# A sixth place for weight chunks, gate weights loaded in the mixing stage, and key and value weights loaded during the prefix

### Which function is being tuned?

```python
h = rms_norm(x, norm_mix_g[i])
proj = h @ w_in[i]
q, k, v, z, xbc, dt_raw, g_att, g_ssm = jnp.split(proj, offsets, axis=-1)
o_att = window_attention(q, k, v, ...) @ w_o_attn[i]
o_ssm = ssd_mixer(z, xbc, dt_raw, ...) @ w_o_ssm[i]
mixed = jax.nn.sigmoid(g_att) * o_att + jax.nn.sigmoid(g_ssm) * o_ssm
x = x + (mixed @ w_out[i]).astype(x.dtype)
x = x + peer(rms_norm(x, norm_ffn_g[i]), w_peer_q[i], peer_sub_keys[i], peer_u[i], peer_v[i])
ple_gate = jax.nn.sigmoid(rms_norm(x, norm_ple_g[i]) @ w_ple_gate[i])
x = x + ((p[i] @ w_ple[i]) * ple_gate).astype(x.dtype)
```

### Which lines change?

- `Stream` has six places. Four are as before; the fifth (`stream.fifth`) lies in the mixing stage's memory; the sixth lies over row slots 4 and 5 of the experts' ring and takes chunk 19 alone. `PLACE_OF` names the place of each chunk: chunks 1 to 18 go round the first five, chunks 20 to 24 take places 1, fifth, 2, 3, 0. A load waits for the use of the last chunk that lay in its place, five earlier for most, six earlier for chunks 20 to 24.
- Chunk 0, keys and values, has places of its own in the prefix's memory, and is loaded in three DMAs behind weight tile 10. `later_sums` has one buffer instead of two, and `from_state` lies over two of the `work` tiles.
- At the end of the prefix SP loads chunks 1 to 4 instead of 0 to 3. Chunk 5 waits for the end of the scan (`states_added`).
- The gate chunks 23 and 24 are loaded by the mixing stage's loop, behind the query chunks.
- The own rows of x and the embedding weights wait for output 11 as before, but no more for chunk 15; they count on one semaphore with the experts' inputs. Chunk 19 waits for the last `sum_up`.
- The gather into slot 4 waits for the queries of heads 0 and 1.
- Further moves of memory: `gates[0]` over `x_t`, `ple` over the embedding weights, `gated` ahead of the stages and used for the squares too; the zeroing of `prob` comes later in VectorE's order.
- The room for descriptors of GpSimd's DMAs is 8192 bytes of each partition instead of the default 16384.

```diff
@@ Stream
-    PLACES = 4
+    PLACES, FIFTH, SIXTH = 4, 4, 5
+
+    PLACE_OF = (None,) + (4 * (2, 3, 0, 1, FIFTH))[:18] + (SIXTH, 1, FIFTH, 2, 3, 0)
...
+    def occupants(self, c):
+
+        return [b for b in range(c) if self.PLACE_OF[b] == self.PLACE_OF[c]]
 
     def place(self, c):
 
-        return self.places[:, (c + self.PLACES // 2) % self.PLACES, :, :]
+        if self.PLACE_OF[c] == self.SIXTH:
+            return self.sixth
+        return self.fifth if self.PLACE_OF[c] == self.FIFTH else self.places[:, self.PLACE_OF[c], :, :]
...
     def wait(self, engine, c):
-        engine.wait_ge(self.arrived[c % self.PLACES], 16 * (c // self.PLACES + 1))
+        engine.wait_ge(self.arrived[self.PLACE_OF[c]], 16 * (len(self.occupants(c)) + 1))
@@ prefix_stage
-        later_sums = square[:, :, :].rearrange("p b (h t) -> p b h t", h=HEADS_PER_GROUP)
+        later_sums = square[:, 0, :].rearrange("p (h t) -> p h t", h=HEADS_PER_GROUP)
...
+        kv_weights = [kv_apart[:, k, :] for k in range(KD - 3)] + [square[:, 1, at:at + HALF] for at in (0, HALF)]
+        kv_weights.append(kv_last)
@@ prefix_stage, sync
                 load(n)
+                if n == X_AT + 2:
+
+                    sp.wait_ge(dt_turned, 1)
+                    rows, end = a["w_stream"][0:P, :], (KD - 3) * HALF
+                    sp.dma_start(flat(kv_apart[:]), rows[:, 0:end]).then_inc(kv_in, 16)
+                    sp.dma_start(square[:, 1, :], rows[:, end:end + T]).then_inc(kv_in, 16)
+                    sp.dma_start(kv_weights[KD - 1], rows[:, end + T:]).then_inc(kv_in, 16)
 
             sp.wait_ge(rest_used, 1)
-            for c in range(stream.PLACES):
-                if c == stream.PLACES // 2:
+            for c in range(1, stream.PLACES + 1):
+                if c == 1 + stream.PLACES // 2:
                     sp.wait_ge(product, CONV_TILES)
                 stream.load(sp, a["w_stream"], c)
@@ prefix_stage, gpsimd
             for g in range(GROUPS):
-                if g >= 2:
-                    pool.wait_ge(segments_read, 2 * (g - 1))
+                if g >= 1:
+                    pool.wait_ge(segments_read, 2 * g)
@@ prefix_stage, tensor
                 pe.wait_ge(evacuated, CONV_TILES - 1)
-                stream.wait(pe, 0)
+                pe.wait_ge(kv_in, 48)
@@ ExpertInputs
-    def load_embedding(self, engine, a):
+    def load_last(self, engine, a, x_own):
+        engine.dma_start(x_own[:], a["x_own"]).then_inc(self.arrived, 16)
         engine.dma_start(flat(self.w_ple), a["w_ple"]).then_inc(self.arrived, 16)
@@ mix_stage, sync
-            for c in range(stream.PLACES, GATE_CHUNK):
-                wait_used(sp, c - stream.PLACES)
+            for c in range(stream.PLACES + 1, GATE_CHUNK + 2):
+                if stream.occupants(c):
+                    wait_used(sp, stream.occupants(c)[-1])
+                if c == stream.PLACES + 1:
+                    sp.wait_ge(states_added, GROUPS)
                 if c == QUERY_CHUNK:
 
                     sp.wait_ge(product, made(BY_ACT - 1))
-                    sp.dma_start(x_own[:], a["x_own"]).then_inc(x_own_in, 16)
-                    experts.load_embedding(sp, a)
+                    experts.load_last(sp, a, x_own)
+
+                    sp.wait_ge(summed_up, KV_HEADS)
                 stream.load(sp, a["w_stream"], c)
@@ mix_stage, vector
-            dve.memset(prob[:, :, :, 0:HALO], 0.0).then_inc(zeroed, 1)
...
                 gate_y(g)
+            link(dve.memset(prob[:, :, :, 0:HALO], 0.0))
             tops(0)
@@ peer_stage
+        OF_QUERIES = range(4, 6)
+        stream.sixth = flat(rows[:, OF_QUERIES[0]:OF_QUERIES[-1] + 1, :]).rearrange("p (k n) -> p k n", n=HALF)
@@ peer_stage, sync
-            for c in (GATE_CHUNK, GATE_CHUNK + 1):
-
-                sp.wait_ge(queried, 2 * (c - stream.PLACES - QUERY_CHUNK) + 2)
-                stream.load(sp, a["w_stream"], c)
@@ peer_stage, gpsimd
+                if slot == OF_QUERIES[0]:
+
+                    pool.wait_ge(queried, 2)
@@ build_program
-    nc = bass.Bass("TRN2", target_bir_lowering=False)
+    nc = bass.Bass("TRN2", target_bir_lowering=False, dynamic_dma_scratch_size=8192)
```

More of the change, by code:

```diff
@@ L231, in prefix_stage @@
         dt = sb("dt", [P, BLOCKS, SSM_HEADS])
-        work = [sb(f"work{k}", [P, BLOCKS, SSM_HEADS]) for k in range(4)]
+        work_place = sb("work", [P, 4, BLOCKS, SSM_HEADS])
+        work = [work_place[:, k, :, :] for k in range(4)]
+        from_state = work_place[:, 0:2, :, :].rearrange("p a b c -> p (a b c)")
         step = sb("step", [P, BLOCKS, SSM_HEADS])
@@ L246, in prefix_stage @@
         a_in = [sem(f"a_in{b}") for b in range(DEPTH)]
-        sums_in = [sem(f"sums_in{b}") for b in two]
+        sums_in, kv_in = sem("sums_in"), sem("kv_in")
         (gain_in, small_in, wdt_in, taps_in, high, low, product, evacuated, convolved, silued, turned, b_kept, skipped,
@@ L664, in segment_decays @@
                     head = HEADS_PER_GROUP * g + h
-                    ins = act.activation(decay[:, g % 2, h, :], later_sums[:, g % 2, h, :], ACT.Exp, bias=neg_own[:, head:head + 1])
+                    ins = act.activation(decay[:, g % 2, h, :], later_sums[:, h, :], ACT.Exp, bias=neg_own[:, head:head + 1])
                     if h % 4 == 3:
@@ L933, in load @@
             engine.dma_start(dst[:], source).then_inc(self.arrived, 16)
-        self.all = 16 * (len(loads) + 1)
-    def load_embedding(self, engine, a):
+        self.all = 16 * (len(loads) + 2)
+    def load_last(self, engine, a, x_own):
+        engine.dma_start(x_own[:], a["x_own"]).then_inc(self.arrived, 16)
         engine.dma_start(flat(self.w_ple), a["w_ple"]).then_inc(self.arrived, 16)
@@ L976, in mix_stage @@
         attended_hi, attended_lo = (sb(what, [P, Q_TILES, P], F32R) for what in ("attended_hi", "attended_lo"))
-        prob = sb("prob", [P, 2, 4, 2 * P])
         top, neg_top, sink_gap, sink_exp, denom, inverse = (
             sb(what, [P, 2, 4]) for what in ("top", "neg_top", "sink_gap", "sink_exp", "denom", "inverse"))
-        gates = sb("gates", [P, 2, D])
-        y_mean, y_root, y_aux = (sb(what, [P, GROUPS]) for what in ("y_mean", "y_root", "y_aux"))
+        gates = (flat(x_t[:, :, :]), sb("gates", [P, D]))
+        y_norm = sb("y_norm", [P, 3, GROUPS])
+        y_mean, y_root, y_aux = (y_norm[:, n, :] for n in range(3))
         y_gain = sb("y_gain", [P, X_TILES])
@@ L990, in mix_stage @@
         x_own = sb("x_own", [P, D])
+        with nc.sbuf_tensor("mix_fifth_rest", [P, KD, HALF], F32R) as fifth_rest:
+            stream.fifth_rest = fifth_rest[:]
+        stream.fifth = sb("fifth", [P, KD, HALF])
         s_acc = ps("s_acc", [P, 4, 2 * P])
@@ L1793, in scalar @@
                 act.wait_ge(x1_made, half + 1)
[L1794 removed]
+                square_half(gated, x1, half, x1_squares).then_inc(x1_squared, 1)
             act.wait_ge(inverted, 1)
```

66 lines of the change are left out of this document (33 added, 33 removed).

### What did one profiled run look like?

One profiled execution on the slowest core, in us unless ns is written; L12 is line 12 of the kernel. 1 busy time (PEld: TensorE's weight loads), 2 busy tenths in 40 slices (PEclk: granted clock), 3 DMA queues, 4 the chain that ended last, 5 costly groups with the idle time before them and its releaser, 6 DMA issues.

```text
span 914.4 us, 10159 instructions; the slowest of 8 cores (906.0 to 914.4 us)
## 1 busy us (share of the span) xinstructions
PE 771.9 (84%) x3078; PEld 507.5 (55%) x3078; DVE 570.6 (62%) x1016; ACT 293.0 (32%) x536; POOL 182.5 (20%) x176
## 2 busy tenths in 40 slices
PE   7999999999999999999981585787768778766877
PEld 6678888888888757657770242243424234222325
DVE  5577686685766637688956554565655465575553
ACT  7244331321313137677612121021212021222423
POOL 0307000000000000000011441443334423343330
PEclk8999999999999999999995998897988979798799
DMA  8603320111100679988999999999999999999991
GB/s 246 179 24 101 132 68 25 53 41 47 47 1 1 188 246 323 316 292 283 325 343 342 312 341 335 326 335 326 342 332 335 340 326 328 341 330 316 330 341 58
DMA packets 31702, 212.93 MB, mean 233 GB/s; under 512 B 4528, under 2 KB 6160, under 8 KB 12064
## 3 DMA queue, kind: packets, MB, share of 16 engines
q0 software_dynamic: 20096, 138.04, 45.5%
q1 hardware_dynamic: 11408, 74.23, 24.9%
q10 hardware_dynamic: 144, 0.00, 0.0%
HBM read 211.69 MB, written 0.57 MB: 232 GB/s over the span
## 4 chain that ended last, share of the span: by engine, by line
PE 49%; DMA 28%; DVE 9%; issue 7%; ACT 4%; POOL 2%; DVEq 0%; POOLq 0%; ACTq 0%; SPq 0%
DMA peer_rows<-in_peer_uv,peer_expert 22%; PE prefix_odd_banks L369 12%; PE banks L369 11%; PE peer_expert_acc L1756 8%; DMA stream<-in_w_stream 3%; DVE peer_rows L1966 3%; PE prefix_sums L525 3%; POOL peer_rows L1650 2%; PE banks L1077 2%; PE prefix_turn L487 2%; PE banks L1096 2%; PE banks L1097 2%; PE banks L1098 2%; DMA peer_rows<-in_peer_uv,peer_expert_half 2%; PE banks L400 2%
## 5 line engine op out<-in xcount | busy, mean ns | idle before, releaser
L1756 PE MATMUL peer_expert_acc<-peer_rows,peer_diagonal 128*128 128x512 f32 x508 | 269.1, 689 | 123.3 <-ACT peer_diagonal L1836 123.1
L1756 PEld LDWEIGHTS peer_expert_acc<-peer_rows,peer_diagonal 128*128 128x128 f32 x508 | 109.4, 222 | 275.7 <-issue 275.7
L1650 POOL DMA_INDIRECT peer_rows<-in_peer_uv,peer_expert x126 | 146.8, 1165 | 547.4 <-DVE peer_expert L1906 292.3
L1966 DVE SCALAR_TENSOR_TENSOR peer_rows<-peer_rows,peer_h 128x1024 f32<-128x1024 f32 x128 | 154.9, 1225 | 126.0 <-DMA peer_rows<-in_peer_uv,peer_expert 123.7
L1831 ACT ACTIVATE peer_hidden<-peer_hidden 128x4 f32<-128x4 f32 (+1 forms) x41 | 8.4, 205 | 301.4 <-DVE peer_rows L1966 301.4
L369 PE MATMUL banks<-split_input,prefix_w_hi 128*128 128x512 f32 x320 | 89.9, 402 | 3.4 <-ACT split_input L597 2.2
L369 PE MATMUL prefix_odd_banks<-split_input,prefix_w_hi 128*128 128x512 f32 x320 | 90.3, 404 | 0.0
L756 DVE SCALAR_TENSOR_TENSOR prefix_conv<-prefix_padded,prefix_taps,prefix_conv 128x1024 f32<-128x1024 f32 x60 | 77.1, 1285 | 6.3
L369 PEld LDWEIGHTS banks<-split_input,prefix_w_hi 128*128 128x128 f32 x320 | 59.7, 190 | 18.7 <-issue 5.3
L369 PEld LDWEIGHTS prefix_odd_banks<-split_input,prefix_w_hi 128*128 128x128 f32 x320 | 60.2, 190 | 15.8 <-issue 2.0
L369 PE MATMUL banks<-split_input,prefix_w_lo 128*128 128x512 f32 x160 | 50.7, 398 | 0.0
(11 more groups left out here) (362 smaller groups left out, 1054.8 us busy)
## 6 DMA issues: line engine op xcount, KB each, us to landing
stream<-in_w_stream SPq DMA_DIRECT2D x25, 2048.0 KB, 13.0
prefix_w_raw<-in_w_xbc SPq DMA_DIRECT2D x24, 512.0 KB, 4.0
prefix_staging<-in_x_t SPq DMA_DIRECT2D x8, 512.0 KB, 5.6
prefix_square<-scratch_sums POOLq DMA_DIRECT2D x4, 512.0 KB, 5.0
peer_rows<-in_peer_uv,peer_expert POOLq DMA_INDIRECT x126, 11.3
halo_h<-in_x_t SPq DMA_DIRECT2D x1, 1024.0 KB, 8.8
bias<-scratch_rel_row POOLq DMA_DIRECT2D x1, 1024.0 KB, 7.7
experts_keys<-in_peer_keys SPq DMA_DIRECT2D x1, 1024.0 KB, 13.0
```

The costliest lines, as they stand in the source:

```text
L1650: pool.indirect_dma_start(rows[:, slot % RING, :], None, a["peer_uv"], bass.IndirectOffsetOnAxis(ap=expert[:, slot:slot + 1], axis=0)).the ...
L1756: mm = pe.matmul(expert_acc[:, half, :], diagonal[:, slot % DIAGONALS, :], rows[:, slot % RING, D + half * HALF:D + (half + 1) * HALF], st ...
L1966: dve.scalar_tensor_tensor(out=u, in0=u, scalar=1.0, in1=h[:], op0=ALU.mult, op1=ALU.mult, accum_out=hidden[:, slot:slot + 1]).then_inc(do ...
```

### How fast was the old version?

| what | value |
| --- | --- |
| median of 3 runs | 919.91 us (917.74 to 921.8) |
| the profiled execution | 915.94 us |
| its span, slowest core (5) | 914.4 us (all cores 906.0 to 914.4) |
| TensorE busy | 771.9 us, 84% |
| VectorE busy | 570.6 us, 62% |
| ScalarE busy | 293.0 us, 32% |
| GpSimd busy | 182.5 us, 20% |
| moved by DMA | 212.93 MB, 233 GB/s in the mean |
| of it gathers and other DMAs of GpSimd | 138.04 MB |

### What did the forecast say?

The prediction took TensorE as the bound until about 460 us and DMA after it. 6.3 us for one more place plus 0.8 for idle room gave 7.1, so 919.9 becomes 912.8 us, range 908.5 to 919.5.

### Faster or slower?

Faster: a run takes 0.91% less time than it did.

The changed kernel takes 911.57 us, the median of 4 runs (910.03 to 911.83), where the kernel before had 919.91. The ratio is 0.9909, 95% interval 0.9894 to 0.9924: 8.4 us less, with 7.0 to 9.8 inside the interval. In the profiled execution (911.53 us, spans 902.2 to 909.9 us) the slowest core is core 6; before it was core 5.

A forecast was written before the change was run, and what follows sets the result against it.

The forecast's parts named there:

- DMA as the bound from 430 us, bytes paid in full: From 430 us to the last gather, the end moves by bytes no longer there, at 332 GB/s.
- Rival 1: Gathers: the ring of eight row slots sets the pace, so only 0 to 3 us gained, 917 to 920; chance 0.19.
- One more place: Chunk loads from 304 us: chunk 0 goes to the prefix, leaving 2.10 MB less, 6.3 us; more if idle time is filled.
- Room that was idle: Window 430 to 450 us: own rows, embedding weights and chunk 19 go earlier, 0.26 MB more moved, 0.8 us gained.
- Chunk 0 in the prefix: Three more DMAs on SP's queue near 89 us; next weight tile lands by about 101, cover 13 us, nothing gained or lost.
- the step sums, the memset: Prefix: one step-sum buffer, cover 4 us, costs 0 to 2, taken as 0. Mixing stage: memset moved on VectorE, 0.
- Mixing stage: Chunks come earlier, but TensorE waited only 2.3 us for split weights; gain 0 to 2.3 us, taken as 0.
- Row slots 4 and 5: Gather 4 also waits for chunk 19's use by two heads; cover 6.6 us, so no delay.
- Gate chunks ahead of the first gathers: At 473 us 3.4 MB lies ahead; row 0 at 490 if loads go first, 2 us late, no byte lost.
- Descriptor room: GpSimd's DMA descriptor scratch halved from 16384 to 8192 bytes of a partition; taken as 0 us.
- Rival 3: Gathers: 8192 bytes hold too few descriptors for eight gathers, so slower; 1 us a round already gives 944; chance 0.05.
- Rival 2: Splits' 2.3 us return too, or unmixed queues serve rows a little faster: 9 to 12 us, 908 to 911; chance 0.10.

The follow-up runs named there:

- extra_two: Changed kernel with two more 2 MB loads, used by nothing, among the gathers from about 755 us; ratio 1.0075 to the kernel before.
- kv_late: Changed kernel with chunk 0's three loads put back at 304 us, ahead of chunks 1 and 2; ratios to the kernel before 0.9940, repeated 0.9924.
- four_places: Changed kernel with chunks 1 to 18 going round four places, the fifth used for chunk 24 alone; ratio 1.0006 to the kernel before.
- no_sixth: Changed kernel with five places only, chunk 24 loaded at about 473 us, gather 4 without the extra wait; ratios to the kernel before 0.9952, repeated 0.9949.
- scratch_before: Kernel before the change with 8192 instead of 16384 bytes for GpSimd's DMA descriptors, nothing else; ratio 1.0002.
- third set: Follow-up runs on one further chip, where the kernel before takes 913.4 us; the changed kernel run again there has ratio 0.9925.
- second set: Follow-up runs on another chip, where the kernel before takes 931.7 us; the changed kernel run again there has ratio 0.9913.
- early_last: Changed kernel with own rows of x and embedding weights loaded behind chunk 15 instead of chunk 18; ratio 0.9896 to the kernel before, repeated 0.9896.

### Why was the prediction right, and where it was not?

**DMA as the bound from 430 us, bytes paid in full: right.** `extra_two` added them and paid 12 to 15 us for 12.6. Rival 1, the ring of eight sets the pace, is out. The reading of one round (19.6 us against 12.6) rested on less than it seemed, as single rounds of the changed kernel differ by 5 us with no chunk beside them (9.6 to 14.9); over the four rounds from 540.79 to 598.37 it was 57.6 for 50.4, 7.2 us.

**One more place, 6.3 us: right in size, wrong in its cause.** The prediction said that one chunk less lies ahead at 304 us, number 0, which goes to the prefix, and that this is what DMA no longer has to do. As bookkeeping of the changed kernel that holds: its trace has 24.2 MB before 304 us for 22.0, and 51.1 for 51.0 MB from there to 473 us. As a cause it does not. `kv_late` puts the chunk back at 304 and loses nothing that shows; `four_places` leaves it in the prefix and gains nothing. Places are what was short: the fifth lets a load go one release earlier, so that DMA has work in time that was idle, and it doesn't matter whether that idle time is taken by chunk 0 at 320 us or left empty after chunk 0 went at 89. The sentence "if it finds idle time to fill, more" did not come about: 320 to 345 us is still at 0.79 in the mean of the cores, and without the place a chunk sent to the prefix only leaves a hole. That the figure came out was luck: the place and the prefix's load are one chunk each, and I counted one.

**Room that was idle, 0.8 us: too small.** The window I took for it, 430 to 450, moved no more than before (312 GB/s for 319). But the sixth place, which was to bring it, is worth 2 to 4 us by `no_sixth` and its repeat beside the fifth place, and nothing without it (`four_places`). The ledger sees 0.4 MB behind 430 us, 1.2 us; which of the later issues (chunk 19 at 438, chunk 24 at 473) makes the time was not tried apart.

**Chunk 0 in the prefix, the step sums, the memset: right, nothing.** The three times stand where they stood. Chunk 0 had landed by 102.9 us, 11 us ahead of the rounding at 113.91, and the thin cover of 4 us held too.

**Mixing stage, 0: right.** TensorE waits 2.1 us for the splits where it waited 2.3, and what it waits for is VectorE. And a first gather 2 us later (`kv_late`) shows no cost, as argued.

**Row slots 4 and 5: right.** Gather 4 goes at 478.84 with TensorE's second head done at 472.2.

**Gate chunks ahead of the first gathers: right that no byte is lost, wrong in the order.** I reckoned 490 us for row 0 if all loads go first. It was dotted at 486.92 without waiting for DMA, and the next row was waited for (3.3 us). The DMA views of the changed kernel show that the queues are mixed: chunk 24 (issued at 462.27) and row 0 (issued at 472.33), each with its us to landing at the end of the line, and the two queues from 479 to 482 us, SP's first, then GpSimd's (packets, MB, share).

```profile
stream<-in_w_stream SPq DMA_DIRECT2D x1, 2048.0 KB, 25.9
...
peer_rows<-in_peer_uv,peer_expert POOLq DMA_INDIRECT x1, 14.3
...
q1 hardware_dynamic: 43, 0.70, 72.4%
q0 software_dynamic: 41, 0.34, 30.3%
```

Row 0 landed at 486.6, chunk 24 only at 488.2. What the Trainium skill says ("DMA: Bandwidth & Descriptors", Queues, rings and completion order), that each DMA engine serves its queues in turn, agrees with that: a row queued behind chunks of another queue does not wait for all of them. The 3.4 MB that were to lie ahead at 473 us fit this core, which moved 3.3 MB of loads from there on; the mean of the cores is 2.7.

**Descriptor room, 0: right**, by `scratch_before`. Rival 3 is out at this size.

**The sum.** 7.1 us were forecast and 8.4 measured (interval 7.0 to 9.8); in the third set it is 6.9 (0.0075 x 913.4 us) and in the second 8.1 (0.0087 x 931.7). Rival 2, more than bytes, is not needed: the ledger of the two traces gives 6.5 and 8.1 us. But the interval of 7.0 to 9.8 us holds both the 7.1 forecast and the lower end of rival 2, 9 us, so the time alone does not decide between them.

### What carries over to other kernels?

When one engine's stage ends and a transfer-bound one follows, count the bytes moved by the handover: whatever the loads before it move in idle time comes off the end at full price, and an earlier handover does not. What moves those bytes is depth, places to load into, and not where in time the first load stands; ask of each earlier load whether a place stays behind to use the time it vacates. To find the next gain, look for the windows before the handover in which DMA is not full (0.79 busy in 320 to 345 us and 0.77 in 404 to 430 in the changed kernel, mean of the cores), and for a load whose inputs and place are already free in them, as the own rows and embedding weights were at 409 us.

### What did the runs show of the hardware?

On the chip of the second set TensorE was granted less in the mixing stage. The changed kernel there, core 7, windows:

```profile
330.00:380.00 50.00, 49.94 (x165) 33.09 (x166) 29.49 (x32) 28.29 (x28) 0.00 (x0) 0.85 0.80 271
380.00:430.00 50.00, 50.00 (x190) 29.79 (x188) 34.24 (x69) 34.52 (x79) 0.00 (x0) 0.81 0.70 245
430.00:480.00 50.00, 48.95 (x201) 40.03 (x200) 36.97 (x26) 25.86 (x19) 0.00 (x0) 0.81 0.92 304
```

PEclk 0.85 and 0.81 with TensorE busy for 49 to 50 of each 50 us, where the chips of the result and of the third set granted 1.00 to the same code at the same time. The first gather came 17 us later:

```profile
489.88 1.03 POOL L1680 DMA_INDIRECT peer_rows<-in_peer_uv,peer_expert  x1 [252.14 <-DVE peer_expert L1939]
```

yet the run took only 12 to 17 us more than on the others (923.4 for 911.6 and 906.3), and the change was worth as much (0.991). DMA was 0.70 to 0.92 busy in these windows, but full from 473 to 500 us (0.99 in the mean of the cores), so the loads of the changed kernel were still going when the gathers began. With the own rows loaded early (`early_last`) DMA was only 0.93 busy there. Whether a gain like that depends on the chip's clock is not shown: 1.6 us there and 2.6 in the third set are the same within their intervals.

Chips whose TensorE had its full clock in this stage differ too. The changed kernel took 911.6 us on the chip of the result and 906.3 on that of the third set, and from 500 to 880 us its cores moved 126.1 MB in the one trace and 127.0 in the other, 0.8 MB apart, which is 2.4 us of the 5.3. The kernel before took 919.9, 915.0 and 913.4 us on the chip of the result and those of the first and third set.
